# A gated delta rule over four chunks: state carried forward, or the queries carried back through it; level products in two or four quadrants of TensorE

## The chip, the cores and the metric

One Trainium2 chip; the program runs on all 8 cores, each with its own copy of the weights in HBM and its own data. There is no traffic between cores. The metric is the device time in microseconds (us) of the slowest core. Time before: 659.84 us, the median of 3 runs (659.5 to 661.09).

## The reference, cut to what matters

A transformer layer for 512 tokens of width 1024: RMSNorm, a combined projection, band attention (mixer A), a gated delta rule (mixer B), a gated merge with an output projection, and then a retrieval over 16384 single-neuron experts. Each core computes the 64 output tokens that are its own. What the change touches is mixer B, for 8 heads of 128 channels:

```python
k_beta, v_beta = k * beta[..., None], v * beta[..., None]
a_mat = where(tri_strict, (k_beta @ k.T) * decay, 0)          # per chunk
t_mat = triangular_solve(eye + a_mat, eye)                    # its inverse
u = t_mat @ v_beta
w = t_mat @ (k_beta * exp(g_cum))
attn_intra = where(tri_incl, (q @ k.T) * decay, 0)
def step(state, ...):                                         # over the chunks
    v_new = u_c - w_c @ state
    o = q_dec @ state + attn_c @ v_new
    state = state * exp(g_last) + k_dec.T @ v_new
```

The kernel takes chunks of 128 tokens, four of them, ending with the core's own 64 tokens. Of the outputs `o` only those of these 64 tokens (queries) are wanted.

## The kernel before, in words

Five engines run their own instruction streams: `pe` (TensorE), `dve` (VectorE), `act` (ScalarE), `pool` (GpSimd) and `sp` (DMA issues). Each is written out by hand, in order, and they meet by semaphores only (`Steps` counts named steps; `dve("P1_0")` in the TensorE stream is a wait for that VectorE step).

The 8 heads are worked through in 4 pairs, `core(p, f)` on TensorE (L910) and on VectorE (L1172). While pair p runs, TensorE's stream is filled with the projections of pair f = p + 1 (class `Front`, 46 units: eight each for k0, k1, v0 and v1, a unit being three 128x512 products in fp32r, and small ones for q, the gate, the sums and the merge gates); in the last pair with the band attention (class `Band`). `fill.go(n)` puts n units at a place of the stream; the tuple `after_gram, ... after_chunks` (L914) deals them out. VectorE does the short convolution of the next pair (`front.go(n)`, 18 taps and two key scalings, L1157 and L1162) between its own steps. ScalarE copies the projections out of their two PSUM banks, does the activations, and splits the weights; POOL makes the decay matrix, kbT (L424), and the weights' low parts; SP loads the weights in a fixed order.

A pair p has these stages, each for both heads x = 0, 1:

1. Keys turned (L930), Gram product (L938), and on VectorE: times decay (L1189, AT), masked halves (L1193), the first inverse TT (L1198).
2. Level 0: TT turned by a product with the identity (L949), copied (L1204). Keys turned are scaled twice, to kbe and kd (L1200, L1201); values turned (L957) and scaled to vb (L1207); L962 is the queries' product with the last chunk's keys.
3. Levels 1 to 5 (L964) double the size of the inverted diagonal blocks, from 2 to 64, in 64x64 halves of the four 128x128 matrices. A level is: A x T (L968), masked on VectorE to P (L1215); then P x T (L977) and T x P (L974), subtracted from T and TT on VectorE (L1221, L1222; at level 5 L1224, L1226). All are 64x64 products in fp32 (two TensorE instructions each). Half a of the rows (partitions 64a to 64a + 63) writes half a of the output, so the products alternate between two of the array's four quadrants. Head 0 comes first, then head 1, each with its own waits. Level 6 joins the halves with products in one quadrant (L985, L991).
4. w turned (L998, nwT L1243) and u (L923).
5. Chunks 0 to 3 forward: v_new = u + nwT's product with the state S (L1008), copied (L1250), kd times v_new (L1018), state updated (L1259, L1261); two handovers between TensorE and VectorE per chunk. At the last chunk the output is the state with the queries (L1011) plus attn (L1021).

After pair 3 a second phase (`finish`) computes the output projection and the expert retrieval with gathers by POOL's DMA queue.

## Time and profile before

| | us |
|---|---|
| median of 3 runs | 659.84 |
| profiled execution, its own time | 659.91 |
| its span (slowest of the 8 cores) | 658.1 |
| spans of the 8 cores | 646.0 to 658.1 |
| TensorE matmul busy | 506.8 (77%) |
| VectorE busy | 343.7 (52%) |
| GpSimd busy | 266.7 (41%) |
| ScalarE busy | 164.9 (25%) |

The profile shows one execution on the slowest core. The span runs from the first to the last instruction; the execution's own time has 1.8 us more around it. A row of a timeline merges neighbouring instructions of one line: start, length from the first start to the last end, and the count; "x16" for TensorE counts instructions, two for each fp32 product. "PE" is TensorE's matmuls, "DVE" VectorE, "ACT" ScalarE, "POOL" GpSimd. A TensorE instruction's length holds its latency; the pitch from start to start is what it occupies.

### The profile page before, as it was taken

Reading aid. Unit: us, or ns where it says so; the run is one execution under the profiler, and the core shown is the slowest. Engines: PE = TensorE matmul, PEld = TensorE weight load, DVE = VectorE, ACT = ScalarE, POOL = GpSimd, SP = SyncE. Lnnn points to the kernel's source line nnn. Section 1 sums busy time; section 2 is a strip of 40 time slices with the busy share of each in tenths; the row PEclk is TensorE's granted clock in tenths of the full one; section 3 lists DMA queues with packets and bytes.
Section 4 is the critical chain, followed back from the end, with each engine's and each line's share of the span. In section 5 each row is a group of like instructions: output and inputs, shape, how many; then the busy total and the mean of one; then the engine's idle time right before and its main releaser. Section 6 shows DMA issues by size and latency. Waiting matters only on the chain. (4 is left out here: it accounts for less than half of the span.)

```text
span 658.1 us, 10665 instructions; the slowest of 8 cores (646.0 to 658.1 us)
## 1 busy us (share of the span) xinstructions
PE 506.8 (77%) x4284; PEld 323.7 (49%) x4284; DVE 343.7 (52%) x791; ACT 164.9 (25%) x298; POOL 266.7 (41%) x219
## 2 busy tenths in 40 slices
PE   3696898999999999997999999881453526655566
PEld 1354577877888788776877854550111001000001
DVE  3754866547655765473332212167668466533443
ACT  2546601245134513453223232121001010000000
POOL 0530844106410543037232110047887878778000
PEclk9896989999999999997999999896785657565557
DMA  8623672306511551138503039959999999999992
GB/s 243 209 71 101 202 234 103 103 27 195 161 66 65 189 165 66 65 113 271 210 2 128 1 124 322 316 201 319 337 331 324 334 332 326 328 325 328 331 308 86
DMA packets 31729, 131.06 MB, mean 199 GB/s; under 512 B 4512, under 2 KB 5152, under 8 KB 27968
## 3 DMA queue, kind: packets, MB, share of 16 engines
q0 software_dynamic: 18432, 67.12, 30.8%
q1 hardware_dynamic: 13248, 63.25, 29.5%
q8 instruction: 35, 0.57, 0.3%
q14 instruction: 14, 0.11, 0.0%
HBM read 130.04 MB, written 0.31 MB: 198 GB/s over the span
## 5 line engine op out<-in xcount | busy, mean ns | idle before, releaser
L53 PE MATMUL ps<-h_lo,w_hi 128*128 128x512 f32 x192 | 89.9, 468 | 8.9 <-issue 4.3
L97 POOL TENSOR_TENSOR w_lo<-late,w_hi 128x1024 fp32r<-128x1024 f32 x24 | 58.6, 2453 | 85.6 <-ACT w_hi L91 65.1
L1550 PE MATMUL ps<-out_w,pf_spread 128*64 128x512 f32 x128 | 53.7, 962 | 47.1 <-DVE pf_spread L1737 25.4
L55 PE MATMUL ps<-h_hi,w_hi 128*128 128x512 f32 x192 | 77.0, 401 | 0.0
L54 PE MATMUL ps<-h_hi,w_lo 128*128 128x512 f32 x192 | 76.4, 398 | 0.0
L1726 DVE SCALAR_TENSOR_TENSOR pf_product<-late,pf_h_rows 128x1024 f32<-128x1024 f32 x32 | 39.1, 1228 | 46.7 <-DMA late<-in_down,pf_index 46.7
L1726 DVE SCALAR_TENSOR_TENSOR pf_product<-query_w,pf_h_rows 128x1024 f32<-128x1024 f32 x32 | 38.9, 1231 | 31.8 <-DMA query_w<-in_down,pf_index 31.7
L1550 PEld LDWEIGHTS ps<-out_w,pf_spread 128*64 128x64 f32 x128 | 10.0, 194 | 90.4 <-DMA out_w<-in_up,pf_index 46.7
L1550 PE MATMUL ps<-pf_up_rest,pf_spread 128*64 128x512 f32 x72 | 30.8, 976 | 29.7 <-DMA pf_up_rest<-in_up,pf_index 14.9
L53 PEld LDWEIGHTS ps<-h_lo,w_hi 128*128 128x128 f32 x192 | 37.1, 193 | 27.5 <-issue 15.1
L1467 POOL DMA_INDIRECT query_w<-in_down,pf_index x32 | 33.1, 1033 | 43.4 <-DVE pf_rest L1694 35.1
L55 PEld LDWEIGHTS ps<-h_hi,w_hi 128*128 128x128 f32 x192 | 36.7, 191 | 8.5
L424 POOL TENSOR_TENSOR mb_kbT<-mb_squares 128x512 f32<-128x512 f32 x8 | 11.9, 1501 | 70.8 <-DVE mb_squares L1162 70.8
L54 PEld LDWEIGHTS ps<-h_hi,w_lo 128*128 128x128 f32 x192 | 37.2, 194 | 5.2 <-issue 1.7
L1472 POOL DMA_INDIRECT out_w<-in_up,pf_index x32 | 36.3, 1134 | 8.6 <-issue 8.1
L1535 ACT ACTIVATE pf_gelu<-pf_dots 128x4 f32<-128x4 f32 (+2 forms) x18 | 3.7, 205 | 138.5 <-DVE pf_product L1726 138.5
L1467 POOL DMA_INDIRECT late<-in_down,pf_index x32 | 33.8, 1056 | 8.6 <-issue 8.6
L1215 DVE TENSOR_TENSOR mb_prod<-ps,c_masks 128x256 f32<-128x256 f32 x40 | 16.7, 422 | 34.8 <-PE ps L968 34.1
L1550 PEld LDWEIGHTS ps<-pf_up_rest,pf_spread 128*64 128x64 f32 x72 | 5.7, 196 | 54.8 <-DMA pf_up_rest<-in_up,pf_index 26.3
L1550 PE MATMUL ps<-late,pf_spread 128*64 128x512 f32 x56 | 20.0, 820 | 12.0 <-DMA late<-in_up,pf_index 10.5
L974 PE MATMUL ps<-mb_TT,mb_prod 64*64 64x64 f32 x640 | 27.0, 221 | 2.5 <-DVE mb_prod L1215 2.3
L1221 DVE TENSOR_TENSOR mb_T<-mb_T,ps 128x256 f32<-128x256 f32 x32 | 13.5, 421 | 29.5 <-PE ps L977 29.5
(271 smaller groups left out, 1007.9 us busy)
## 6 DMA issues: line engine op xcount, KB each, us to landing
late<-in_w_small SPq DMA_DIRECT2D x18, 1024.0 KB, 7.0
late<-in_w_kv SPq DMA_DIRECT2D x24, 512.0 KB, 8.6
late<-in_w_proj SPq DMA_DIRECT2D x3, 2048.0 KB, 9.4
mb_squares<-rows_dram SPq DMA_DIRECT2D x8, 512.0 KB, 8.2
out_w<-in_w_out SPq DMA_DIRECT2D x2, 2048.0 KB, 13.3
query_w<-in_w_query SPq DMA_DIRECT2D x2, 2048.0 KB, 25.7
late<-in_w_query SPq DMA_DIRECT2D x2, 2048.0 KB, 18.6
mb_x<-in_xT SPq DMA_DIRECT2D x4, 512.0 KB, 8.6
```

What stands on the lines that cost most here:

```text
L53: pe.matmul(out, w_hi, x_lo, start=first, stop=False)
L54: pe.matmul(out, w_lo, x_hi, start=False, stop=False)
L55: return pe.matmul(out, w_hi, x_hi, start=False, stop=last)
L97: pool.tensor_tensor(self.part(self.lo, m), self.part(self.raw, m), self.part(self.hi, m).bitcast(F32), ALU.subtract).then_inc(self.lo_mad ...
L424: pool.tensor_tensor(kbT[:, x], kT[:, x], rows[:, x, 0, :], ALU.mult).then_inc(done, 1)
L974: ins = pe.matmul(of(wide[x], 1)[half, m, :], prod[half, x, m, :], TT[half, x, m, :], start=True, stop=True)
L1215: dve.tensor_tensor(prod[:, x], of(low[x], 0), mask(l), ALU.mult).then_inc(done, 1)
L1221: dve.tensor_tensor(T[:, x], T[:, x], of(wide[x], 0), ALU.subtract).then_inc(done, 1)
L1467: pool.indirect_dma_start(down_slot(n), None, down_dram, rows(n)).then_inc(down_in[n % DOWN_RING], 16)
L1472: pool.indirect_dma_start(up_slot(n), None, up_dram, rows(n)).then_inc(up_in[n % UP_RING], 16)
L1550: ins = pe.matmul(ps[halves[half], bank, part], x, weights[:, columns[half]][:, part], start=first, stop=last)
L1726: dve.scalar_tensor_tensor(out=product[:, n % 2, :], in0=down_slot(n), scalar=1.0, in1=h_rows[:], op0=ALU.mult, op1=ALU.mult, accum_out=do ...
```

## The change

- `kd`, `kbe`, `vb`, `nwT`, `vn` and `S` go. Keys and values turned are copied unscaled (`k_rows`, `v_rows`). kT is kept in two places in turn, as it is now needed to the end of a pair.
- The chunks run from 3 to 0. What is carried is `asked` (128 channels x 64 queries per head): from it `met` (what the queries ask of a chunk's positions), `solved` (the inverse's product with it, scaled twice), whose product with `v_rows` adds to the output in PSUM, and with `k_rows` is taken from `asked`. Three handovers per chunk.
- The level products of head 1 are stored with their halves swapped at every other product, so that the two heads' products take all four quadrants; both heads come in one group, with one wait, and VectorE handles both in one operation.
- Where level 6 wrote the upper half of TT_whole, it now writes the lower half of T_whole, with the two heads in different quadrants.
- The fill units, the taps and the band's steps are dealt out anew.

```diff
+             + both([f"P{LEVELS}", f"T{LEVELS}"])
+             + [f"{s}{c}" for c in range(NT - 1, -1, -1) for s in ("met", "solved", "asked")
+                if (s, c) not in (("met", NT - 1), ("asked", 0))])
 dve_decay = Steps(sem("dve_decay"), ["x", "neg_abs", "e_plus_1", "neg_rate", "part", "rest", "corr", "log1p", "pos",
                                  "softplus", "g", "gc", "last_minus", "egc_cols", "cols", "begc_cols"])
 dve_band = Steps(sem("dve_band"), ["sc", "top", "inv"])
...
 causal = masks[:, LEVELS:LEVELS + 2, :].rearrange("p a i -> p (a i)").unsqueeze(1).to_broadcast([P, NT, P])
+both_turns = lambda n: ps[:, TURN[0]:TURN[1] + 1, P * n:P * n + OWN]
+lower_of = (SECOND, FIRST)
...
-    after_gram, after_turn, after_levels, after_whole, after_w, after_chunks = (
-        (5, (2, 2), [(3, 5)] * (LEVELS - 1), (3, 3), (2, 2), [(6, 5), (6, 5), (6, 4), (1, 6)]) if f is None else
-        (4, (1, 1), [(1, 2), (1, 4), (1, 2), (1, 2), (1, 2)], (1, 1), (2, 1), [(3, 3), (3, 2), (2, 2), (1, 2)]))
+    after_gram, after_turn, after_levels, after_whole, after_steps = (
+        (5, (2, 2), [(3, 5)] * (LEVELS - 1), (3, 3), (5, 4, 4, 4, 4, 4, 4, 4, 1, 3, 6)) if f is None else
+        (5, (2, 1), [(1, 2), (1, 3), (1, 2), (1, 2), (1, 2)], (2, 2), (2, 2, 2, 2, 2, 2, 2, 2, 1, 1, 0)))
...
-    for x in X:
-        dve(f"TT0_{x}")
-        for m, a, c, half in halves:
-            ins = pe.matmul(of(low[x], 0)[half, m, :], TT[half, x, m, :], masks[half, EYE, :], start=True, stop=True)
-        ins.then_inc(pe_core.sem, 1)
+    dve("TT0_1")
+    if p:
+        pe.wait_ge(act_tail.sem, act_tail.after("raw_1", p - 1))
+        pe.sem_inc(passed, 1)
+    for m, x, a, half, swapped in quadrants:
+        ins = pe.matmul(of(low[x], 0)[half, m, :], TT[swapped, x, m, :], masks[swapped, EYE, :], start=True, stop=True)
+        if m == NT - 1 and a == 1:
+            ins.then_inc(pe_core.sem, 1)
...
-        for x in X:
-            dve(f"T0_{x}" if l == 1 else f"TT{l - 1}_{x}")
-            for m, a, c, half in halves:
-                ins = pe.matmul(of(low[x], 0)[half, m, :], AT[half, x, m, half], T[half, x, m, :], start=True, stop=True)
-            ins.then_inc(pe_core.sem, 1)
+        dve("T0_1" if l == 1 else f"T{l - 1}")
+        for m, x, a, half, swapped in quadrants:
+            ins = pe.matmul(of(low[x], 0)[swapped, m, :], AT[half, x, m, half], T[half, x, m, :], start=True, stop=True)
+        ins.then_inc(pe_core.sem, 1)
         fill.go(after_levels[l - 1][0])
-        for x in X:
-            dve(f"P{l}_{x}")
-            for m, a, c, half in halves:
-                ins = pe.matmul(of(wide[x], 1)[half, m, :], prod[half, x, m, :], TT[half, x, m, :], start=True, stop=True)
-            for m, a, c, half in halves:
-                if l < LEVELS - 1 or a == 0:
-                    ins = pe.matmul(of(wide[x], 0)[half, m, :], TT[half, x, m, :], prod[half, x, m, :],
-                                    start=True, stop=True)
-            ins.then_inc(pe_core.sem, 1)
+        dve(f"P{l}")
+        for m, x, a, half, swapped in quadrants:
+            ins = pe.matmul(of(low[x], 0)[half, m, :], TT[swapped, x, m, :], prod[swapped, x, m, :],
+                            start=True, stop=True)
+        ins.then_inc(pe_core.sem, 1)
+        for m, x, a, half, swapped in quadrants:
+            if l < LEVELS - 1 or a == 1:
+                ins = pe.matmul(of(wide[x], 1)[swapped, m, :], prod[swapped, x, m, :], TT[swapped, x, m, :],
+                                start=True, stop=True)
+        ins.then_inc(pe_core.sem, 1)
...
-    for x in X:
-        dve(f"TT{LEVELS - 1}_{x}")
+    dve(f"T{LEVELS - 1}")
+    for x in X:
         for m in range(NT):
-            ins = pe.matmul(of(low[x], 0)[SECOND, m, :], AT[FIRST, x, m, SECOND], T[FIRST, x, m, :], start=True, stop=True)
+            ins = pe.matmul(of(low[x], 0)[lower_of[x], m, :], AT[FIRST, x, m, SECOND], T_whole[FIRST, x, m, FIRST],
+                            start=True, stop=True)
         ins.then_inc(pe_core.sem, 1)
...
+    dve(f"TT{LEVELS - 1}")
     for x in X:
         dve(f"P{LEVELS}_{x}")
         for m in range(NT):
-            ins = pe.matmul(of(wide[x], 0)[FIRST, m, :], prod[SECOND, x, m, :], TT_whole[SECOND, x, m, SECOND],
+            ins = pe.matmul(of(wide[x], 0)[SECOND, m, :], TT[lower_of[x], x, m, :], prod[lower_of[x], x, m, :],
...
-    for x in X:
-        dve(f"TT{LEVELS}_{x}")
-        for m in range(NT):
-            ins = pe.matmul(four(TURN[x])[:, m, :], kbe[:, x, m, :], TT_whole[:, x, m, :], start=True, stop=True)
+    gaps = iter(after_steps)
+    dve(f"T{LEVELS}_1")
+    for c in range(NT - 1, -1, -1):
+        if c < NT - 1:
+            dve(f"asked{c + 1}")
+            for x in X:
+                ins = pe.matmul(both_turns(2)[:, x, :], kT[:, x, of_chunk(c)], asked[:, x, :], start=True, stop=True)
+            ins.then_inc(pe_core.sem, 1)
+            fill.go(next(gaps))
+            dve(f"met{c}")
+        for x in X:
+            ins = pe.matmul(both_turns(0)[:, x, :], T_whole[:, x, c, :], (met if c < NT - 1 else attnT)[:, x, :],
+                            start=True, stop=True)
         ins.then_inc(pe_core.sem, 1)
-        fill.go(after_w[x])
-    for x in X:
-        u(0, x).then_inc(pe_core.sem, 1)
-    for c in range(NT):
+        fill.go(next(gaps))
+        dve(f"solved{c}")
+        if c:
+            for x in X:
+                ins = pe.matmul(both_turns(1)[:, x, :], k_rows[:, x, c, :], solved[:, 1, x, :], start=True, stop=True)
+            ins.then_inc(pe_core.sem, 1)
         for x in X:
-            if c:
-                dve(f"S{c - 1}_{x}")
-                state = S[:, x, c % 2, :]
-                pe.matmul(ps[:, (wide, low)[c % 2][x], 0:HD], nwT[:, x, c, :], state, start=False,
-                          stop=True).then_inc(pe_core.sem, 1)
...
-            if c + 1 < NT:
-                u(c + 1, x)
-        fill.go(after_chunks[c][0])
-        for x in X:
-            dve(f"vn{c}_{x}")
-            if c < NT - 1:
-                pe.matmul(ps[:, TURN[x], HD * (c % 2):HD * (c % 2) + HD], kd[:, x, c, :], vn[:, x, :],
-                          start=True, stop=True).then_inc(pe_core.sem, 1)
-            else:
-                pe.matmul(ps[:, wide[x], OUT], vn[:, x, :], attnT[:, x, :], start=False,
-                          stop=True).then_inc(pe_core.sem, 1)
-        fill.go(after_chunks[c][1])
+            ins = pe.matmul(ps[:, wide[x], OUT], v_rows[:, x, c, :], solved[:, 0, x, :], start=(c == NT - 1), stop=(c == 0))
+            if c == 0:
+                ins.then_inc(pe_core.sem, 1)
+        fill.go(next(gaps))
...
-        dve.tensor_tensor(TT[:, x], mask(EYE), prod[:, x], ALU.subtract).then_inc(done, 1)
-    for x in X:
-        dve.tensor_tensor(kbe[:, x], four(TURN[x]), head_col(x, BEGC), ALU.mult).then_inc(done, 1)
-        dve.tensor_tensor(kd[:, x], four(TURN[x]), head_col(x, ELAST), ALU.mult).then_inc(done, 1)
+        for half, swapped in zip(own_half, own_half[::-1] if x else own_half):
+            ins = dve.tensor_tensor(TT[swapped, x], mask(EYE)[half], prod[half, x], ALU.subtract)
+        ins.then_inc(done, 1)
+    for x in X:
+        dve.tensor_copy(k_rows[:, x], four(TURN[x])).then_inc(done, 1)
...
-        for x in X:
-            pe(f"AxT{l}_{x}")
-            dve.tensor_tensor(prod[:, x], of(low[x], 0), mask(l), ALU.mult).then_inc(done, 1)
+        pe(f"AxT{l}")
+        dve.tensor_tensor(prod[:], of_both(low, 0), mask(l).unsqueeze(1).to_broadcast([P, 2, NT, CH]), ALU.mult) \
+            .then_inc(done, 1)
+        front.go((0, 0, 0, 1, 1, 1)[l])
+        pe(f"TxP{l}")
+        if l < LEVELS - 1:
+            ins = dve.tensor_tensor(T[:], T[:], of_both(low, 0), ALU.subtract)
+        else:
+            for half in own_half:
+                ins = dve.tensor_tensor(T_whole[half, :, :, half], T[half], of_both(low, 0)[half], ALU.subtract)
+        ins.then_inc(done, 1)
+        pe(f"PxT{l}")
+        if l < LEVELS - 1:
+            ins = dve.tensor_tensor(TT[:], TT[:], of_both(wide, 1), ALU.subtract)
+        else:
+            for x in X:
+                half = lower_of[x]
+                ins = dve.tensor_tensor(TT[half, x], TT[half, x], of(wide[x], 1)[half], ALU.subtract)
+        ins.then_inc(done, 1)
...
-        front.go((0, 0, 3, 3, 0, 3)[l])
+        front.go((0, 1, 1, 2, 1, 1)[l])
...
-        dve.tensor_scalar(prod[SECOND, x], of(low[x], 0)[SECOND], -1.0, None, ALU.mult).then_inc(done, 1)
+        half = lower_of[x]
+        dve.tensor_scalar(prod[half, x], of(low[x], 0)[half], -1.0, None, ALU.mult).then_inc(done, 1)
+    front.go(1)
-        dve.tensor_copy(TT_whole[FIRST, x, :, SECOND], of(wide[x], 0)[FIRST]).then_inc(done, 1)
-    front.go(3)
-    for x in X:
-        pe(f"wT_{x}")
-        dve.tensor_scalar(nwT[:, x], four(TURN[x]), -1.0, None, ALU.mult).then_inc(done, 1)
+        dve.tensor_copy(T_whole[SECOND, x, :, FIRST], of(wide[x], 0)[SECOND]).then_inc(done, 1)
+    front.go(2)
...
+    for c in range(NT - 1, -1, -1):
+        if c < NT - 1:
+            pe(f"met{c}")
+            dve.tensor_tensor(met[:], both_turns(2), of_heads(ELAST, c).unsqueeze(2).to_broadcast([P, 2, OWN]),
+                              ALU.mult).then_inc(done, 1)
+            if f is None and c == 0:
+                band_scores(3)
+            front.go((1, 1, 0)[c])
+        pe(f"solved{c}")
+        dve.tensor_tensor(solved[:], both_turns(0).unsqueeze(1).to_broadcast([P, 2, 2, OWN]),
+                          of_heads(slice(BETA, BEGC + 1, BEGC - BETA), c).unsqueeze(3).to_broadcast([P, 2, 2, OWN]),
+                          ALU.mult).then_inc(done, 1)
+        front.go((3, 0, 1, 0)[c])
+        if f is None and c in (0, 1):
+            band_inverse(3 - c)
+        if c:
+            pe(f"asked{c}")
+            if c == NT - 1:
+                ins = dve.tensor_tensor(asked[:], qdT[:, p % 2], both_turns(1), ALU.subtract)
+                for x in X:
+                    ins = dve.scalar_tensor_tensor(out=asked[:, x, :], in0=asked[:, x, :], scalar=egl[:, p % 2, x, c:c + 1],
+                                                   in1=both_turns(1)[:, x, :], op0=ALU.mult, op1=ALU.subtract)
+            ins.then_inc(done, 1)
+            if f is None and c == NT - 1:
+                band_inverse(1)
+            if f is None and c == NT - 2:
+                band_scores(2)
+            front.go((0, 1, 1, 0)[c])
```

## Rows read from the trace of the kernel before

**Rows 1.** Stretch, length; busy PE, PEld, DVE, ACT, POOL (count); PEclk, DMA share, GB/s.
```profile
164.00:195.00 31.00, 30.83 (x558) 26.18 (x559) 18.36 (x44) 7.64 (x14) 10.85 (x7) 1.00 0.37 120
195.00:222.50 27.50, 27.11 (x195) 21.40 (x194) 15.41 (x31) 14.76 (x25) 5.66 (x8) 1.00 0.14 49
...
409.00:658.00 249.00, 136.59 (x516) 41.07 (x514) 128.81 (x365) 19.69 (x46) 139.73 (x128) 0.65 0.91 303
```

**Rows 2.** Waits of TensorE, 94 to 409 us: in total, times, longest.
```profile
PE ps L840 <- ACT mb_ovar L660: 4.8, 1, 4.8
...
PE ps L53 <- ACT mb_x L494: 1.7, 6, 0.4
```

**Rows 3.** Timeline (TensorE) and chain that ended last, at the end of the pairs.
```profile
406.91 1.03 PE L708 MATMUL ps<-late,o_a 128*64 128x512 f32 x4
...
411.54 8.27 DMA pf_place_of<-in_place_of
```

**Rows 4.** Timeline, level 2 of pair 1: start, length, engine, line, shape, count, [idle before].
```profile
169.64 1.15 PE L968 MATMUL ps<-mb_T,mb_AT 64*64 64x64 f32 x32
...
170.37 0.89 DVE L1215 TENSOR_TENSOR mb_prod<-ps,c_masks 128x256 f32<-128x256 f32 x2 [1.60 <-PE ps L968]
...
171.05 0.40 PE L54 MATMUL ps<-h_hi,w_lo 128*128 128x512 f32 x1
...
171.29 0.39 PE L55 MATMUL ps<-h_hi,w_hi 128*128 128x512 f32 x1
...
171.61 0.68 PE L974 MATMUL ps<-mb_TT,mb_prod 64*64 64x64 f32 x16
172.12 0.63 PE L977 MATMUL ps<-mb_prod,mb_TT 64*64 64x64 f32 x16
172.59 0.63 PE L974 MATMUL ps<-mb_TT,mb_prod 64*64 64x64 f32 x16
```

**Rows 5.** Timeline of TensorE: one quadrant (pair 1), then three at work (pair 3).
```profile
194.38 1.14 PE L985 MATMUL ps<-mb_T,mb_AT 64*64 64x64 f32 x16
...
359.42 0.65 PE L883 MATMUL ps<-mb_squares,mb_qa 64*64 64x512 f32 x2
359.44 0.67 PE L991 MATMUL ps<-mb_TT_whole,mb_prod 64*64 64x64 f32 x8
359.90 0.60 PE L883 MATMUL ps<-mb_squares,mb_qa 64*64 64x512 f32 x2
```

**Rows 6.** Timeline of TensorE: full-array products, pair 1.
```profile
162.68 0.56 PE L962 MATMUL ps<-mb_qT,mb_squares 128*128 128x64 f32 x4
...
208.11 0.38 PE L1008 MATMUL ps<-mb_S,h_full 128*128 128x128 f32 x2
...
208.55 0.39 PE L1008 MATMUL ps<-mb_S,h_full 128*128 128x128 f32 x2
```

**Rows 7.** Timeline of VectorE, 129 to 160 us (chunks of pair 0, start of pair 1).
```profile
129.98 2.30 DVE L1157 SCALAR_TENSOR_TENSOR mb_x<-mb_x,c_conv 128x511 f32<-128x511 f32 x3
...
149.94 0.29 DVE L1250 COPY mb_vn<-ps 128x128 f32<-128x128 f32 x1 [0.15 <-PE ps L1008]
150.14 3.29 DVE L1157 SCALAR_TENSOR_TENSOR mb_squares<-mb_x,c_conv,mb_squares 128x511 f32<-128x511 f32 x3
155.57 1.51 DVE L1189 TENSOR_TENSOR mb_AT<-ps,late 128x512 f32<-128x512 f32 x2 [2.13 <-PE ps L938]
157.00 1.73 DVE L1193 TENSOR_TENSOR mb_prod<-mb_AT,c_masks 64x256 f32<-64x256 f32 x4
...
159.44 0.68 DVE L1200 TENSOR_TENSOR h_full<-ps,mb_cols 128x512 f32<-128x512 f32 x1
```

**Rows 8.** Timeline of TensorE, start of pair 1.
```profile
153.48 1.09 PE L930 MATMUL ps<-ident,mb_squares 128*128 128x128 f32 x8
154.41 1.95 PE L938 MATMUL ps<-mb_kbT,mb_squares 128*128 128x128 f32 x16
```

**Rows 9.** DMA issues: KB each, median us to landing.
```profile
late<-in_w_kv SPq DMA_DIRECT2D x24, 512.0 KB, 8.6
```

More of the change, by code:

```diff
@@ L182, in mixers @@
         TT = sb("TT", [P, 2, NT, CH])
-        TT_whole = sb("TT_whole", [P, 2, NT, P])
+        T_whole = sb("T_whole", [P, 2, NT, P])
         rms = AT[:, 0].rearrange("p m i -> p (m i)")
-        vb, kbe, kd = (h_full[:, 2 * n:2 * n + 2, :].rearrange("p x (m e) -> p x m e", e=HD) for n in range(3))
-        nwT = h_full[:, 6:8, :].rearrange("p x (m i) -> p x m i", i=P)
-        vn = sb("vn", [P, 2, HD])
-        S = sb("S", [P, 2, 2, HD])
+        v_rows, k_rows = (h_full[:, 2 * n:2 * n + 2, :].rearrange("p x (m e) -> p x m e", e=HD) for n in range(2))
+        kT_of = (squares[:, 2:4, :], h_full[:, 4:6, :])
+        asked = sb("asked", [P, 2, OWN])
+        met = sb("met", [P, 2, OWN])
+        solved = sb("solved", [P, 2, 2, OWN])
         o_raw = sb("o_raw", [P, 2, OWN])
@@ L257, in mixers @@
                         both(["turn_k"]) + both(["gram"]) + both(["T0"]) + both(["turn_v"]) + both(["attn"])
-                        + both([f"{s}{l}" for l in range(1, LEVELS + 1) for s in ("AxT", "TxP")] + ["wT"])
-                        + both([f"{s}{c}" for c in range(NT - 1) for s in ("v_new", "state")])
-                        + both([f"v_new{NT - 1}", "out"]))
+                        + [f"{s}{l}" for l in range(1, LEVELS) for s in ("AxT", "TxP", "PxT")]
+                        + both([f"{s}{LEVELS}" for s in ("AxT", "TxP")])
+                        + [f"{s}{c}" for c in range(NT - 1, -1, -1) for s in ("met", "solved", "asked")
+                           if (s, c) not in (("met", NT - 1), ("asked", 0))] + both(["out"]))
         pe_tail = Steps(sem("pe_tail"), ["sums_o"])
@@ L297, in mixers @@
                          both(["A", "A0", "TT0"])
[L298 to L302 removed]
+                         + both(["k_rows", "T0", "v_rows", "attn"])
+                         + [f"{s}{l}" for l in range(1, LEVELS) for s in ("P", "T", "TT")]
+                         + both([f"P{LEVELS}", f"T{LEVELS}"])
+                         + [f"{s}{c}" for c in range(NT - 1, -1, -1) for s in ("met", "solved", "asked")
+                            if (s, c) not in (("met", NT - 1), ("asked", 0))])
         dve_decay = Steps(sem("dve_decay"), ["x", "neg_abs", "e_plus_1", "neg_rate", "part", "rest", "corr", "log1p", "pos",
@@ L317, in mixers @@
         own_half = [slice(CH * a, CH * a + CH) for a in (0, 1)]
+        both_turns = lambda n: ps[:, TURN[0]:TURN[1] + 1, P * n:P * n + OWN]
+        quadrants = [(m, x, a, own_half[a], own_half[a ^ x]) for m in range(NT) for x in X for a in (0, 1)]
         FIRST, SECOND = own_half
+        lower_of = (SECOND, FIRST)
         of_chunk = lambda m: slice(m * P, m * P + P)
@@ L1206, in core @@
                     pe(f"turn_v_{x}")
-                    dve.tensor_tensor(vb[:, x], four(TURN[x]), head_col(x, BETA), ALU.mult).then_inc(done, 1)
+                    dve.tensor_copy(v_rows[:, x], four(TURN[x])).then_inc(done, 1)
                 for x in X:
```

63 lines of the change are left out of this document (11 added, 52 removed).

## The prediction

> **What bounds the kernel now.** I read first the busy times by stage [rows 1], in which the three stretches are the level stage of pair 1, its chunk stage, and all that follows the pairs. TensorE is busy 30.83 of 31.0 us in the first and 27.1 of 27.5 us in the second, at a granted clock of 1.00, while VectorE is busy for 18.4 and 15.4 us. Second, who TensorE waited for from 94 to 409 us [rows 2]: 4.8 us once in the last pair and 1.7 us in six pieces are among the largest. So from 94 us on TensorE's own instruction stream sets the time, and the fill (projections of the next pair, or the band attention) covers the waits of the pair's chain. Third, what comes after [rows 3]: the last projection starts at 406.91 us, and of the next phase's small loads, issued behind it, the one from 411.54 us takes 8.27 us to land; the following 249 us are 91% DMA by the busy share [rows 1]. None of that is touched and its start hangs on the end of the pairs, so each us saved ahead of 409 us is a us of the span. The span is 658.1 us in an execution that took 659.91 us; the median of the three runs is 659.84 us, so the sum is made against 659.9 us.
>
> **The quadrants.** What a level product costs is seen in three rows. With two quadrants in use, the 16 instructions of one head (8 products, an fp32 product being two) take 172.59 - 172.12 = 0.47 us to the next group, 8 in each quadrant, 58 ns each [rows 4]. With one quadrant (level 6) 16 instructions span 1.14 us, of which the last one's 0.22 us is latency: 0.92 / 15 = 61 ns each [rows 5]. So a quadrant takes an instruction every 58 to 61 ns, whatever the other does. In the last pair three quadrants are seen at work together: two 64x512 products of the band (L883) start at 359.42 us and eight instructions of L991, in a third quadrant, start beside them from 359.44 us and keep 58 ns [rows 5]. Hence with four quadrants 32 instructions should take 8 x 58 = 0.47 us in place of 0.93 us. Bounds: at best that halving, at worst no gain (0.93 us stays); I take the halving, since three of the four are shown.
>
> Groups of 32 in a pair: the turned identity product (L949) once, L968 five times, L974 five times, L977 five times (in level 5 it has one quadrant per head, and the heads now run beside each other), level 6's L985 once. That is 17 x 0.47 = 8.0 us. L991's two heads also fall in different quadrants, but the second waits for its own VectorE step: 0.3 of 0.47 us. Together 8.3 us per pair.
>
> **The chunks.** Out go 32 full-array products per pair (wT 8, u 8, nwT with the state 6, the state with qd 2, kd with vn 6, vn with attn 2), 64 instructions; four start in 208.55 - 208.11 = 0.44 us, 110 ns each [rows 6]. In come 28 (T_whole 8, k_rows 6, v_rows 8, kT 6), 56 instructions with 64 moving columns. Nearest row: L962, also 128x128 weights and 64 columns: 4 in 0.56 us, (0.56 - 0.28) / 3 = 0.095 us each [rows 6]; the other end is 110 ns. 7.0 - 5.3 = 1.7 us saved per pair (0.9 us at the other end). With the quadrants: 10.0 us less TensorE work per pair, 40 us in all.
>
> **VectorE.** Out: two of four 0.68 us row scalings (kbe, kd become one copy [rows 7]) and the two of nwT, of the same size. Two heads in one operation turn 2 x 0.42 us [rows 4] into about 0.68 us, thirteen times. In: four 64-partition subtractions for TT0 in place of two, 0.43 us each, as 64x256 (1.73 / 4) costs what 128x256 (0.89 / 2) does [rows 4, 7]. Net -1.4 - 1.4 - 2.1 + 0.9, about -4 us. The level and chunk stages alone hold 33.8 us of it now [rows 1], a pair about 42, so 38 us in a pair of some 62 us: it does not become the bound by its sum. By its order it can, and that is where gain is lost.
>
> **New waits, per pair.** With less TensorE work between two handovers, the same fill covers less:
> (a) Level, product to P. Now from the end of L968 (169.64 + 1.15 = 170.79 us) to the next step's start are 0.82 us of fill [rows 4], and the second head's product ends 0.47 us after that end. Both heads in one operation: 0.05 + 0.68 + about 0.1 us for the semaphore = 0.83 us. Nothing to 0.15 us per level; 0.5 us per pair.
> (b) Start of a pair. The three v1 taps (3.3 us [rows 7]) follow the last chunk step on VectorE, and TensorE's work between shrinks to v_rows 0.4, turn_k 0.93 and gram 1.7 us, some 3.1 us [rows 8]. The Gram scaling then starts at 3.4 us, and with 1.51 + 1.73 us [rows 7] and four subtractions (1.7 us) TT0 is ready at 8.3 us. TensorE is there at 3.1 us, five fill units of 0.7 us (three products of 0.24 us [rows 4]) and 0.3 us of sums later, 6.9 us, plus 0.1 us for the semaphore. 1.2 us.
> (c) Two k1 taps (between 2.3 x 2/3 = 1.5 and 3.3 x 2/3 = 2.2 us [rows 7]; I take the slower) now stand ahead of "solved3" on VectorE, which needs another 0.42 us; TensorE has T_whole's product and two units, 1.9 us: 0.9 us.
> (d) ScalarE's copying of v0 out of its bank. Already TensorE waits up to 0.4 us for it [rows 2], and less TensorE work now lies ahead of it: between 0.4 us and 1.3 us (its copy and activation, twice a 0.6 us step); 0.8 us.
> (e) The other chunk handovers: three per chunk instead of two. One is 0.3 us of latency [rows 6], 0.29 to 0.42 us of VectorE [rows 4, 7] and a semaphore, 0.8 to 1.0 us, under two units of 1.4 us. A tap (1.1 us) put in between still fits, as the next result is 1.9 us away. Without this cover each of the 11 would cost 0.9 us. 0.6 us for what does not fit.
> Sum 4.0 us for pairs 0 to 2. Pair 3 has five units where the others have two, so (a), (c), (d) and (e) vanish there: 1.2 us of (b), 0.4 us in the band's chains, and the one 4.8 us wait (for ScalarE's mb_ovar [rows 2]) grows by the 0.5 us that L949 gives up: 2.1 us.
>
> The weight loads, POOL's low parts and the q tiles keep their places in their queues. POOL is busy 16.5 of 58.5 us [rows 1], so a pair of 62 us leaves them covered by TensorE's other work; with that cover gone each late weight load would cost TensorE its landing, 8.6 us [rows 9]. I take nothing.
>
> **Sum.** 3 x (10.0 - 4.0) + (10.0 - 2.1) = 25.9 us. 659.9 - 25.9 = **634 us**.
>
> A rule of the Trainium skill speaks against this. TensorE: Matmul & The Clock Gate, Part 3 (The mechanism), says of matmuls in different tiles that they are in strict order: "MATMULs are pc-monotone in start AND end". An fp32 product's second instruction needs its own quadrant again, so in strict order the next quadrant's product would wait behind it, and four quadrants would give what two give. By that rule the 8.3 us per pair are nothing. The trace disagrees here: the second instructions of L883 start at 359.90 us, after eight later instructions of L991 [rows 5].
>
> **Rivals.**
> *Four quadrants give no more than two* (the change doesn't do what it says). For it: no row shows four at once, and four need an instruction, loads included, every 7 ns, where the rows show one every 15 ns for long. Against it: rows 5. Then only the 1.7 us per pair is saved, (a) to (d) remain for the most part (3 us, since the fuller TensorE covers some), and the merging of heads costs the overlap of one head's VectorE step with the other's products: +1.3 us per pair, **665 us**, slower. It turns slower where the quadrants give under 1.3 us of their 8.3 us. 8%. (The page's rule above, were it to hold, leads to this case.)
> *VectorE's order costs more than I count.* Waits double, 8 us in pairs 0 to 2 and 4 in the last: 659.9 - 40 + 28 = **648 us**. For it: taps are 1 us pieces, VectorE runs strictly in order, and one late step shifts all behind it. Against it: 38 us of work in 62. 17%.
> *Hardly any wait shows*, since the fill was re-dealt over the handovers: 3 us in all, **623 us**. 10%. For it: only 0.17 and 0.4 us in which TensorE is not busy in the two stages now; against it: (b) and (c) are plain sums.
> Some mixture that ends within 0.3% of before: 3%.
>
> **Numbers.** The forecast has 62%, with 628 to 641 us as its own range. Over it: low 623, from the last rival; high 652, the 648 us case and 4 us for quadrants that keep 65 ns in place of 58. Left out are the no-gain case and the outer tails. About 0.3% (2 us) is what a measurement of this kernel can tell from no change. Faster 0.62 + 0.17 + 0.10 less a little = 0.88, same 0.03, slower 0.09.
>
> **What would show it.** Right: L949, L968, L974 and L977's successors each take about 0.6 us for 32 instructions (last start 0.42 us after the first) instead of 1.15 us; a pair takes 62 to 63 us instead of 68; VectorE steps wait less for TensorE, and TensorE shows waits of about 1 us on TT0 and on "solved3"; the phase after the pairs keeps its 249 us. Wrong: groups of 32 that still take 1.1 us; waits of TensorE on VectorE in every chunk step; a granted clock under 1.00 in the level stages; a wait for weights at the head of a pair.

## The result, and the profile after

The changed kernel takes 644.33 us (median of 4 runs, 642.85 to 648.94) where the kernel before takes 659.67 us beside it: a ratio of 0.976, 95% interval 0.972 to 0.980, 15 us faster. That is inside the range (623 to 652), but 10 us short of the forecast of 634. The profiled execution took 642.85 us, its slowest core's span is 641.1 us (core 2; the rows of before are from its own slowest core, 5).

L numbers from here on are the changed kernel's: A x T is L971, T x P L976, P x T L981 (level 6: L989, L997), VectorE's P L1216, the chunk products L1007 to L1022. (The section on the kernel before has two names the wrong way round: there T x P is L977 and P x T L974.)

The timeline of TensorE, a level of pair 1, answers to [rows 4]:

```profile
173.37 0.69 PE L971 MATMUL ps<-mb_T,mb_AT 64*64 64x64 f32 x32
...
174.57 0.40 PE L55 MATMUL ps<-h_hi,w_hi 128*128 128x512 f32 x1
174.97 0.69 PE L976 MATMUL ps<-mb_prod,mb_TT 64*64 64x64 f32 x32
175.45 1.13 PE L981 MATMUL ps<-mb_TT,mb_prod 64*64 64x64 f32 x32
176.51 1.11 PE L773 MATMUL ps<-h_tail,late 128*128 128x68 f32 x8
```

A x T and T x P now take 0.69 us for 32 instructions, the last one's 0.22 us included, in place of 1.15 [rows 4]. P x T still takes 1.13. TensorE's waits from 94 to 395 us, answering to [rows 2] (in total, times, longest):

```profile
PE ps L846 <- ACT mb_ovar L666: 5.4, 1, 5.4
PE ps L981 <- issue: 4.1, 1, 4.1
PE ps L53 <- ACT mb_x L500: 3.8, 3, 1.3
PE ps L976 <- issue: 3.6, 1, 3.6
PE ps L952 <- ACT mb_ovar L669: 1.6, 2, 0.8
PE ps L907 <- ACT mb_x L609: 1.2, 2, 0.9
PE ps L952 <- DVE mb_TT L1200: 0.8, 1, 0.8
...
PE ps L976 <- DVE mb_prod L1216: 0.3, 1, 0.3
```

Two kinds of row are new. The named ones are small beside the old wait of 4.8 us, now 5.4: 1.3 us once a pair for ScalarE, 0.8 us at the turned product (L952). The other two are "issue": TensorE stands for 3.6 us in pair 1 and 4.1 us in pair 2, inside or ahead of a level group, and no semaphore ended it. All eight cores have stalls in the level stages of pairs 1 and 2, the longest of each stage 1.6 to 4.1 us. In 10 of the 16 stages the longest is such an unnamed one, 1.7 to 4.1 us. In the other 6 it is a second kind, 1.6 to 2.8 us long, which core 2 hardly shows (0.3 us): the wait for P, while VectorE is still busy with a tap of the convolution. Core 7, pair 2:

```profile
238.87 2.41 POOL L97 TENSOR_TENSOR w_lo<-late,w_hi 128x1024 fp32r<-128x1024 f32 x1
238.98 2.84 DVE L1159 SCALAR_TENSOR_TENSOR mb_x<-mb_x,c_conv 128x510 f32<-128x510 f32 x1
...
241.75 0.68 DVE L1216 TENSOR_TENSOR mb_prod<-ps,c_masks 128x512 f32<-128x512 f32 x1
...
242.57 0.70 PE L976 MATMUL ps<-mb_prod,mb_TT 64*64 64x64 f32 x16 [2.55 <-DVE mb_prod L1216]
```

The tap takes 2.84 us beside POOL's splitting of a weight (L97), where the next one takes 0.73 us. A mean over the 16 stages gives 2.1 us without a releaser and 1.0 us for VectorE; in the kernel before they are 0.3 and 0.6 us.

The windows around the first unnamed stall of core 2 (length; busy PE, PEld, DVE, ACT, POOL; PEclk, DMA share, GB/s), and of the stages (the chunks and the phase after the pairs answer to [rows 1]):

```profile
159.00:162.00 3.00, 3.00 (x68) 2.66 (x64) 1.87 (x3) 0.42 (x2) 0.00 (x0) 1.00 0.85 203
162.00:164.00 2.00, 1.27 (x14) 0.69 (x10) 0.69 (x1) 0.00 (x0) 0.00 (x0) 1.00 0.90 280
164.00:166.00 2.00, 0.00 (x0) 0.00 (x0) 0.00 (x0) 0.00 (x0) 0.75 (x1) 0.98 0.90 352
166.00:168.00 2.00, 1.12 (x33) 1.12 (x35) 0.08 (x1) 0.00 (x0) 2.00 (x3) 0.50 0.28 104
168.00:170.00 2.00, 2.00 (x30) 1.80 (x28) 1.06 (x2) 0.00 (x0) 2.00 (x3) 0.50 0.02 6
170.00:172.00 2.00, 2.00 (x6) 1.59 (x5) 2.00 (x2) 0.00 (x0) 2.00 (x1) 0.50 0.00 0
```

```profile
157.30:185.00 27.70, 22.83 (x439) 18.57 (x441) 13.34 (x21) 4.68 (x10) 7.19 (x6) 0.88 0.36 117
185.00:213.50 28.50, 28.49 (x270) 22.16 (x262) 15.47 (x32) 15.79 (x25) 5.07 (x4) 1.00 0.18 60
394.70:641.10 246.40, 135.84 (x516) 44.06 (x516) 128.29 (x366) 19.92 (x46) 142.37 (x128) 0.67 0.92 306
```

The DMA engines are 0.90 busy while TensorE stands, the stall ends as they fall idle, and then the granted clock is 0.50 (1.2 GHz in place of 2.4) for more than 6 us (3 to 4 behind the second stall): a stall costs twice, by its length and by the half speed behind it. Behind stalls of both kinds the clock is so for 3 to 10 us, in 14 of the 16 stages. The chunk stage is full (28.49 of 28.5 us), and the phase after the pairs is as long as before (246 against 249 us).

### The profile page after: what moved, and what is told of

It is laid out like the page before. It is cut to its first block and busy times, and to the rows that moved or that the text cites. A ratio compares the mean times of both kernels' runs of the same rounds, so it can differ in the third digit from the quotient of the medians.

```text
span 641.1 us, 10458 instructions; the slowest of 8 cores (629.7 to 641.1 us)
## 1 busy us (share of the span) xinstructions
PE 483.9 (75%) x4252; PEld 303.9 (47%) x4252; DVE 326.5 (51%) x715; ACT 164.8 (26%) x298; POOL 265.6 (41%) x219
## 5 line engine op out<-in xcount | busy, mean ns | idle before, releaser
L97 POOL TENSOR_TENSOR w_lo<-late,w_hi 128x1024 fp32r<-128x1024 f32 x24 | 57.9, 2425 | 82.1 <-ACT w_hi L91 62.4
L1564 PE MATMUL ps<-out_w,pf_spread 128*64 128x512 f32 x128 | 49.2, 893 | 38.4 <-DVE pf_spread L1751 22.1
L54 PE MATMUL ps<-h_hi,w_lo 128*128 128x512 f32 x192 | 77.9, 406 | 0.0
L1481 POOL DMA_INDIRECT query_w<-in_down,pf_index x32 | 37.4, 1169 | 45.2 <-DVE pf_rest L1708 35.8
L1564 PE MATMUL ps<-pf_up_rest,pf_spread 128*64 128x512 f32 x72 | 30.6, 969 | 28.5 <-DVE pf_spread L1751 14.2
L1481 POOL DMA_INDIRECT late<-in_down,pf_index x32 | 35.5, 1110 | 9.8 <-issue 9.4
L1486 POOL DMA_INDIRECT out_w<-in_up,pf_index x32 | 34.5, 1079 | 11.6 <-issue 9.1
L1216 DVE TENSOR_TENSOR mb_prod<-ps,c_masks 128x512 f32<-128x512 f32 x20 | 13.8, 692 | 39.1 <-PE ps L971 39.1
L422 POOL TENSOR_TENSOR late<-late,mb_cols 128x512 f32<-128x512 f32 x8 | 9.2, 1168 | 47.9 <-DMA late<-rows_dram 27.2
L91 ACT CAST w_hi<-late 128x1024 fp32r<-128x1024 f32 x24 | 25.1, 1049 | 2.3 <-DMA late<-in_w_kv 2.3
L981 PE MATMUL ps<-mb_TT,mb_prod 64*64 64x64 f32 x576 | 21.8, 224 | 4.1 <-issue 4.1
```

Source lines behind the costliest of these rows:

```text
L54: pe.matmul(out, w_lo, x_hi, start=False, stop=False)
L91: act.copy(self.part(self.hi, m), self.part(self.raw, m)).then_inc(self.hi_made.sem, 1)
L97: pool.tensor_tensor(self.part(self.lo, m), self.part(self.raw, m), self.part(self.hi, m).bitcast(F32), ALU.subtract).then_inc(self.lo_mad ...
L422: pool.tensor_tensor(decay[:, x], gc[:, x], col(2 * f + x, GC), ALU.subtract).then_inc(done, 1)
L981: ins = pe.matmul(of(wide[x], 1)[swapped, m, :], prod[swapped, x, m, :], TT[swapped, x, m, :], start=True, stop=True)
L1216: dve.tensor_tensor(prod[:], of_both(low, 0), mask(l).unsqueeze(1).to_broadcast([P, 2, NT, CH]), ALU.mult) \
```

## The experiments

Besides the time, the trace gives the length of a pair: from the first A x T of pair 1 to that of pair 2, median of eight cores, and the longest stall: a wait of TensorE in the level stage of pair 1 or 2 with or without a named releaser, other than the one of 1.3 us for ScalarE. "Held" is the third experiment's edit. Differences under 0.4% in time are within the intervals. The edits are shown shortened.

```
                                 time     ratio to before,      pair 1    longest stall in a
                                 us       95% interval          us        pair 1/2 level stage
before                           659.7    -                     68.6      0 to 1.9
changed                          644.3    0.976 (0.972-0.980)   68.2      1.6 to 4.1
P x T ahead of T x P             644.7    (one run)             67.8      1.5 to 4.0
P x T in four quarters           642.2    0.970 (0.967-0.972)   66.8      1.7 to 4.6
levels only                      659.5    0.996 (0.993-0.999)   72.0      1.5 to 4.8
changed, held                    633.6    0.958 (0.955-0.960)   62.4      none over 1
held, P x T in four quarters     628.0    0.952 (0.949-0.956)   60.9      none over 1
before, held                     656.1    0.993 (0.989-0.996)   68.0      none over 1
levels only, held                643.8    0.976 (0.973-0.980)   65.4      none over 1
held, head by head               644.7    0.977 (0.973-0.981)   64.9      none over 1
only the weights held            640.1    0.963 (0.956-0.970)   62.6      0 to 1.4
only the rows held               647.7    0.973 (0.963-0.982)   65.4      1.4 to 2.9
held, four, gate unit first      633.9    0.949 (0.942-0.955)   60.5      none over 1
the same, unit behind sums       628.4    0.950 (0.946-0.955)   60.4      none over 1
```

(The medians of three rows were taken on a chip where the kernel before was slower too: compare ratios.)

**1. Why does P x T not gain? The two groups change places.**

```
   dve(f"P{l}")
+  for ... in quadrants: wide[x], 1 [swapped] <- prod[swapped], TT[swapped]   # P x T
   for ... in quadrants: low[x], 0 [half] <- TT[swapped], prod[swapped]       # T x P
-  for ... in quadrants: wide[x], 1 [swapped] <- prod[swapped], TT[swapped]   # P x T
```

> In each level the group P x T is issued ahead of the group T x P; the products, their quarters and their banks stay. In the changed kernel T x P (first) takes 0.69 us to its last start and P x T (second) 1.13 us, 32 instructions each. Theory A (P x T only has the two diagonal quarters: its operands and its output lie in the same half): P x T stays at 1.1 us though it now comes first, and T x P at 0.7 us though second. Rival B (the second group in a row lacks instructions that were fetched and queued ahead, whatever its quarters): the two figures change places with the order, P x T 0.7 and T x P 1.1 us. Both expect 644 us, 642 to 648, and neither tells of the total.

Timeline, a level of pair 0 (P x T is L977 here, T x P L981):

```profile
106.90 1.09 PE L977 MATMUL ps<-mb_TT,mb_prod 64*64 64x64 f32 x30
107.78 0.27 PE L981 MATMUL ps<-mb_prod,mb_TT 64*64 64x64 f32 x2
107.80 0.25 PE L977 MATMUL ps<-mb_TT,mb_prod 64*64 64x64 f32 x2
107.86 0.66 PE L981 MATMUL ps<-mb_prod,mb_TT 64*64 64x64 f32 x30
108.45 0.77 PE L773 MATMUL ps<-h_tail,late 128*128 128x68 f32 x5
```

P x T comes first and still needs 0.93 us to its last start, T x P comes second and needs 0.52; over all cores and levels the medians are 0.93 and 0.52 us (0.91 and 0.48 in the old order). So it isn't the place in the stream. The code says why: L981 (of the changed kernel) reads partitions `swapped` and writes to `swapped`. Both heads' products lie on the diagonal of the array, two quadrants for 32 instructions, while L971 and L976 read one half and write `half` or `swapped`, which are all four. Theory A holds. The rows also show T x P starting at 107.78 us, ahead of two instructions of P x T that were issued before it.

**2. P x T in four quadrants.** Its result may lie in the other half, if VectorE moves it back.

```
-  wide[x], 1 [swapped, m] <- prod[swapped], TT[swapped]                      # levels 1 to 4
+  wide[x], 1 [half, m] <- prod[swapped], TT[swapped]
-  dve.tensor_tensor(TT[:], TT[:], of_both(wide, 1), ALU.subtract)
+  dve.tensor_tensor(TT[:, 0], TT[:, 0], of(wide[0], 1), ALU.subtract)
+  for half, swapped in zip(own_half, own_half[::-1]):
+      ins = dve.tensor_tensor(TT[swapped, 1], TT[swapped, 1], of(wide[1], 1)[half], ALU.subtract)
```

> P x T of the second head writes to the other half, so that in levels 1 to 4 its 32 instructions lie in all four quarters; VectorE's subtraction for T transposed then takes three instructions instead of one (half of them across halves). Theory A (quarters): the group takes 0.7 us instead of 1.13, 0.44 x 4 levels x 4 pairs = 7 us less, of which VectorE's longer step gives a little back where the next T x P waits for it: 638 us, 635 to 642. Rival B (supply of instructions): the group stays at 1.0 to 1.1 us, and the time at 644 us or above it by VectorE's added work, 643 to 649.

```profile
175.47 0.69 PE L976 MATMUL ps<-mb_prod,mb_TT 64*64 64x64 f32 x32 [0.74 <-DVE mb_prod L1216]
175.96 0.68 PE L981 MATMUL ps<-mb_TT,mb_prod 64*64 64x64 f32 x32
176.57 1.11 PE L773 MATMUL ps<-h_tail,late 128*128 128x68 f32 x8
```

P x T, second in a row, falls to 0.68 us: theory A again. But the time, 642.2 us, is only 2 to 4 us under the changed kernel's, not 7: the unnamed stalls grew, from 2.1 to 2.5 us in the mean level stage.

**3. Held loads: where do the stalls come from?** In the changed kernel SP issues the next weights (w_kv, 2 MB) and four broadcasts of rows (1.5 MB) in one burst, from 144.9 to 159.7 us before pair 1's stall, and it is in flight in the first half of the levels. Two small tiles (2 MB) stand behind it in SP's order, but go out only from 177.7 us, as SP waits for their buffers. All but the first piece of weights and two of the broadcasts are held back:

```
-  w.load(sp, f + 1); rows_of(f); small.load(sp, 4 * f + 2); small.load(sp, 4 * f + 3)
+  w.load(sp, f + 1, pieces=(0,)); rows_of(f)                         # the gc rows alone
+  sp.wait_ge(pe_core.sem, pe_core.after("AxT3", f - 1))
+  w.load(sp, f + 1, pieces=(1,)); small.load(sp, 4 * f + 2)
+  sp.wait_ge(pe_core.sem, pe_core.after(f"PxT{LEVELS - 1}", f - 1))
+  w.load(sp, f + 1, pieces=(2,)); small.load(sp, 4 * f + 3); w.load(sp, f + 1, pieces=(3,))
+  other_rows_of(f)
```

> SP holds the second to fourth piece of the next weights, two of the small ones and the broadcasts of the other rows back until the levels of the pair are half done, or done; the sum of bytes stays. Theory E (in pairs 1 and 2 the fetch of instructions stands behind that burst of transfers, so that TensorE stops for 3 to 4 us with no releaser and its clock is at half for about 3 us after): the stalls of over 2 us in the level stages of pairs 1 and 2 go, and the half clock with them, 3 to 5 us per pair in two pairs, less what a weight that comes late costs: 638 us, 635 to 641. Rival F (the denser levels outrun the fetch whatever the other queues do): the stalls stay, 644 us, 642 to 648. Rival G (the held pieces come late for the next pair's projections): a new wait for weights of up to 8 us in some pair, and 646 us or more.

633.6 us, 12 us under the changed kernel by the two ratios (1.84% of 660), twice what theory E put on it (638 us, 635 to 641). TensorE's waits, 94 to 395 us:

```profile
PE ps L855 <- ACT mb_ovar L675: 5.4, 1, 5.4
PE ps L53 <- ACT mb_x L509: 3.8, 3, 1.3
PE ps L961 <- ACT mb_ovar L678: 1.6, 2, 0.8
PE ps L916 <- ACT mb_x L618: 1.2, 2, 0.9
...
PE ps L961 <- DVE mb_TT L1209: 0.8, 1, 0.8
```

Both "issue" rows are gone, the named waits are the same to 0.1 us, and the granted clock is 1.00 in the level stages of pairs 1 and 2. No weight comes late: theory E, not F or G. What was starved is seen in the DMA queues from 151.9 to 164.6 us. The changed kernel:

```profile
q1 hardware_dynamic: 852, 2.56, 65.4%
q14 instruction: 2, 0.02, 0.6%
```

and with held loads:

```profile
q1 hardware_dynamic: 216, 0.38, 15.7%
q8 instruction: 2, 0.03, 1.0%
q14 instruction: 2, 0.02, 0.5%
```

The page of the profile has 34 transfers of 0.56 MB in q8, 16 KB each. With held loads two of them fall in this stretch, in the changed kernel none: its q8 rests from 151.9 to 164.7 us, while the level stage issues faster than any other. And the one that comes then, in the stretch from 164.6 to 165.8 us, is in 1.2 us before TensorE starts again (at 166.88 us):

```profile
q8 instruction: 1, 0.02, 5.0%
```

The same holds for every unnamed stall. In pairs 0 to 2 of the changed kernel the eight cores have 16 of over 0.5 us, and each ends 1.2 to 1.6 us after a block of q8 is in; so do all 5 of the kernel before, and all 62 of experiments 1 and 2, "levels only" and "only the rows held". So TensorE waited for its next block of instructions there, and holding the transfers back removes it. The stalls for VectorE's P go with the same edit, but in the changed kernel they end 3.4 to 4.7 us after a block, and VectorE is busy through them: they are not the fetch's. With the weights later, POOL's L97 runs beside other taps, and the slowest tap of a level stage takes 1.6 us and not 2.8. What each of the two kinds is worth was not forced apart. The Trainium skill, Runtime: NRT & Kernel Launch, Instruction fetch mechanics, says that each engine's stream is refilled in 16 KiB blocks over a DMA queue of its own, and that dispatch is slower than the filling, so that the fetch is hidden. The block size agrees with q8's rows; "hidden" does not hold here, at 3.6 and 4.1 us of standing.

**4. Which of the held transfers?**

> The changed kernel, with only the weights held back (three pieces of the next w_kv block and two small tiles, 3.5 MB per pair); the broadcasts of the rows (1 MB) go out early as before. Theory E1 (it is the volume in flight in the level stage that delays the fetch, and the weights are most of it): no stall of over 2 us, 634 us, 632 to 638, as with both held. Rival E2 (the broadcasts, whose packets are written from one row to 128 partitions, hold the fetch up): the stalls of pairs 1 and 2 stay, 640 us or more.

> The changed kernel, with only the second pair of broadcasts (1 MB) held until the levels are done; the weights go out at once, ahead of them. Theory E1: the weights' burst is still there in the first half of the levels, the stalls stay for the most part: 642 us, 639 to 646. Rival E2: they go, 634 us, 632 to 638.

Of the 3.5 MB of the first text the two small tiles (2 MB) were not in flight in the level stage anyway; what leaves it there is 1.5 MB of weights, against 1 MB of rows in the second. Weights alone held: no stall over 1 us on seven cores, one of 1.4 us on the eighth, and 62.6 us per pair, as with both. Rows alone held (core 5, 94 to 395 us):

```profile
PE ps L981 <- issue: 2.8, 1, 2.8
PE ps L981 <- DVE mb_prod L1221: 2.3, 1, 2.3
PE ps L986 <- issue: 1.6, 1, 1.6
```

The stalls stay, but shorter: 65.4 us per pair, halfway from 68.2 to 62.4. The unnamed ones fall from 2.1 us in the mean level stage to 1.0, and to 0.2 with the weights held; those for VectorE's P do not (1.8 us, from 1.0). Rival E2, by which holding the rows would be enough, is out, and E1 fits: each part of the burst adds to the delay. That it is the volume alone is not shown, as the two parts differ in kind and order too. The two times have wide intervals, so the pairs' lengths decide here.

**5. The parts of the change, with and without held loads.** "Levels only" is the kernel before with the changed kernel's level loops and their steps on VectorE; chunks, state and fill stay. "Head by head" turns the order of `quadrants` to `for x in X for m in range(NT) for a in (0, 1)`.

> The kernel before with the level products of the changed one in their quarters, and the chunks run forward as before, with the state. Theory A (only A x T, T x P and the turned product come to four quarters, 6.2 us per pair by the 0.46 us that a group of 32 saves; the chunks' reversal brings about 1.5 us per pair): 650 us, 647 to 654. Rival C (the reversed chunks' handovers and the waits of the start eat what the chunks save, and the levels alone give all the gain): 644 us or less, 638 to 646. Rival D (most of the gain is the reversal's): 654 us or more. Where the stall without a named releaser of 3 to 4 us in the level stages of pairs 1 and 2 comes from the denser levels, it is here too, with half the clock after it; where it comes from the new chunk code, it is not.

> The kernel before, with nothing but the held loads. It has few stalls without a releaser (none to two of 1.6 to 1.9 us per core). Theory E (the fetch only falls behind where the stream is dense): 657 us, 654 to 660; the held loads bring the changed kernel 12 us and this one 0 to 4. Rival I (held loads bring the same 12 us whatever the kernel, through less contention in the transfers): 650 us or less.

> The kernel before with the levels in four quarters and the held loads, chunks still forward. Per pair ten groups of 32 at 0.46 us less (4.6 us), less 1.4 us for the wait at the turned product and 0.5 to 1 for the heads that no longer cover each other's VectorE step: 2.4 us per pair under the kernel before with held loads. Theory A with E (without held loads the stalls and the half clock ate this): 647 us, 644 to 651, against 657 without the quarters. Rival D (the quarters bring nothing on the path, the reversal all): 655 us or more.

> The changed kernel with held loads, but each group of products in the order of its heads, so that only two quarters are at work at a time: A x T, T x P and the turned product then take 0.93 us to the last start in place of 0.48, eleven groups a pair. Theory A: 0.45 x 11 = 5 us per pair come back, 20 us: 653 us, 649 to 656. Rival J (VectorE's steps or the handovers bound the levels, so the quarters are worth less): 640 to 648 us.

Levels only gave 659.5 us, a time in rival D's range ("654 us or more"), but not by its cause: held, the same kernel gives 643.8 (just under the 644 to 651 expected), and the kernel before held 656.1. So the levels are worth 0.993 - 0.976 = 1.6%, 11 us, and all but 2.5 us of that was eaten: a pair grew from 68.6 to 72.0 us, with stalls of 1.5 to 4.8 us in each level stage. In 8 of the 16 stages the longest was one for VectorE's P, as three taps run in a row ahead of it in this kernel. Held loads bring the kernel before 5 us (2 to 7 by the interval), not 12: theory E, not I; a sparser stream has less to lose. Head by head the groups of 32 took 0.76 us, not the 0.93 expected: where the first head's quadrants run out, the second head's, which are the other two, have already begun. So it undoes 0.28 us per group rather than 0.46, and 644.7 us is in rival J's range without being its cause: no new wait on VectorE appeared.

With held loads the pairs are undisturbed, and the gain can be split. TensorE's time in pair 1 by line, from each instruction's start to the next one's, median of eight cores (summed from the trace; a wait counts for the line ahead of it):

```
us                                before   levels only   changed     (all three held)
turned product                      1.08          0.62      0.62
A x T                               5.64          3.82      3.12
T x P                               5.09          2.72      2.46
P x T                               4.96          5.21      4.80
level 6                             2.14          2.11      1.78
chunk products                      6.84          6.84      6.08
sums of the norm, wait behind it    0.51          1.82      1.15
turned v, attn                      1.68          1.92      1.24
fill, keys, gram                   40.03         40.39     41.15
a pair                             67.97         65.45     62.40
```

The rest of the change brings 0.976 - 0.958 = 1.9%, 12 us, as much as the levels. Of its 3.05 us per pair the chunk products themselves are 0.8 us; 1.7 us come from the level lines (with their waits) and 1.35 us from the waits at the norm's sums and the turned values, and the fill lines give back 0.8 us. Which of its edits brings these, the dealing out of fill and taps or the smaller VectorE steps, no run separates.

**6. Two waits taken away.** From held loads and P x T in four quadrants (628.0 us), the fill units are put elsewhere: the gate's first unit ahead of the first value unit, `["g0", "v0", "v0", "g1", ...]`, and then also one unit from ahead of `sums_o(p - 1)` to behind it.

> The held loads and P x T in four quarters together. P x T's group took 0.46 us in four quarters and 0.91 in two, and without held loads the gain of that shrank to 4 us of 7, since the stalls in the level stages grew. Theory A with E (the two causes are separate, and the stalls are the transfers' doing): no stall of over 1 us in pairs 1 and 2, the whole 0.45 x 16 = 7 us comes through, 626.5 us, 624 to 630. Rival F (a denser stream outruns the fetch in any case): stalls of 1 to 4 us come back in the level stages, 630 to 634 us. Rival H (VectorE's three instructions for T transposed are on the path): no stalls, new waits on VectorE at T x P, 630 to 634 us.

> Held loads and P x T in four quarters, and in TensorE's list of fill units the gate's first unit (16 products, 1 us) comes ahead of the first value unit instead of behind the second. In the three pairs with such fill TensorE waits 1.3 us there for ScalarE to copy the key projection out of its bank. Theory K (a unit of another bank in between covers most of that wait): the wait falls to 0.3 us, 3 us less than the 628.0 us of held loads with four quarters, a ratio of 0.948 to the kernel before, 625 us, 623.5 to 626.5. Rival L (ScalarE copies the gate's bank ahead of the keys, or what follows is late instead): the wait comes back elsewhere, 628 us.

> Held loads, P x T in four quarters and the gate's unit first, and one fill unit (0.7 to 0.8 us) moved from ahead of the sums for the outputs' norm to behind them, where TensorE waits 0.8 us for ScalarE in pairs 1 to 3 ahead of the turned product. Theory M (the unit covers that wait, and the two covers add up): 0.7 x 3 = 2 us less than the kernel with the gate's unit first; with that at 0.9485 of the kernel before (its interval is wide) a ratio of 0.945, and a pair of 60.0 us from A x T to A x T in place of 60.6. Rival N (what one wait gives back another takes, as when the gate's unit came first: 1.3 us of wait went and the pair shortened by 0.3): 60.5 us per pair, and no change.

Held with four quadrants came out at 628.0 us, 1.5 us less per pair, without stalls: A with E, near the expected 626.5. The gate's unit removed the 1.3 us wait, yet a pair shortened by 0.4 us only (60.9 to 60.5), and the unit behind the sums took it to 60.4: TensorE then waits 0.8 us for VectorE's TT instead of ScalarE. Rival L and rival N: VectorE and ScalarE stand right behind, and the next wait takes over (with the gate's unit first, also two of 0.5 us for VectorE's mb_T_whole). The three ratios, 0.952, 0.949 and 0.950, are not told apart; they are 16 to 18 us under the changed kernel.

## Why the prediction came out as it did

- **Four quadrants: right where they are in use.** Groups in four quadrants take 0.477 us from first to last start, median over all cores; 0.47 was predicted. "MATMULs are pc-monotone in start AND end" (the Trainium skill, TensorE: Matmul & The Clock Gate, Part 3 (The mechanism)) doesn't hold in these rows either: L981 starts at 107.78 us ahead of L977's last two.
- **The step that failed first: "17 groups x 0.47".** I counted P x T among the groups that gain. It reads and writes one half, so its 4 groups of 32 stay at two quadrants (level 5's group, now of 16, went from one quadrant to two as counted: 0.44 us). That is about 2 us of the 8.3 per pair, 8 us in all, and experiment 2 gets 1.5 of the 2 us back. The level products' rows fell by 18.91 - 12.78 = 6.1 us per pair. The diff says it, in one index.
- **The second: "weight loads, POOL, queues ... I take nothing".** I looked at whether the loads land in time, and they do. What they hold up is TensorE's own instructions, whose blocks of 16 KB come late in q8. Held loads give the changed kernel 1.84% and the kernel before 0.72%, so the change adds 1.1%, 7 us. I named the clock under 1.00 in the level stages as a sign of being wrong, and it was 0.50 for 3 to 10 us in 14 of the 16 level stages of pairs 1 and 2.
- **Chunks: the term was mis-sized.** 6.84 to 6.08, 0.8 us per pair for 1.7. The before side was right (7.0); the 56 new instructions cost 109 ns each and not 95. The other end that I gave, 0.9 us, was the right one; the row with 64 columns that I took had only four instructions.
- **Waits: fewer and elsewhere.** On core 2 (a) is 0.3 us once in 300 us, but on other cores up to 2.8 us once in a stage, behind a tap beside L97: 1.0 us in the mean stage for 0.5, and gone with held loads; (b) 0.8 us, for 1.2, and for ScalarE in two pairs of three; (c) and (e) never; (d) 1.3 us, for 0.8, the upper end. Held, the sum is some 2 us per pair for 4.0. The wait before the band's part grew from 4.8 to 5.4 us (0.5 predicted).
- **Sum.** Held, before against changed, is 0.993 - 0.958 = 3.5%, 23 us, and a pair takes 62.4 us ("62 to 63"). That comes near 25.9 partly by luck: per pair the gain from P x T and the chunks was over-sized by 3 us, and the waits against it by about 2. With the 7 us of added stalls the ratios give 16 us, and the times 15.3. So the result lies in the range because the range was wide enough for a cost that the sum did not have.
- **Rivals.** Not "four give no more than two". VectorE's order is a small part at most: 644 us looks like its 648, and its kind of wait is there on most cores, but at 1.0 us in the mean level stage against 0.6 before, where the unnamed stalls rose from 0.3 to 2.1 us.

## What to carry to other kernels

Before counting a tiled product as faster, write down for each group which partitions it reads and which it writes: the pair is its quadrant, and a product whose result returns to its operand's half stays on the diagonal. Where a change makes TensorE's stream denser, look for "issue" gaps under a burst of loads, see whether each ends just after a block of the instruction queue, and spread the burst out or move it; here that was worth 12 us beside the 15 of the change itself. Read the waits on all cores, as the slowest one showed only one of two kinds. And test a part of a change with such a disturbance taken away, since the levels alone seemed to be worth 2.5 us in place of 11.

## What the runs showed of the hardware

- Products of 64x64 issued to four quadrants keep 58 ns per instruction and quadrant after a first step of 0.11 us, 15 ns over all of them: 0.477 us for 32, in more than 150 groups of each line.
- A quadrant's queue doesn't hold the others up: head by head, 16 instructions on the diagonal and then 16 off it took 0.76 us and not 0.93.
- TensorE stood for up to 4.1 us with its operands ready while the DMA engines were 0.90 busy with weights and rows, started again 1.2 to 1.6 us after the next 16 KB block of q8 was in (83 stalls of 83 over 0.5 us, in pairs 0 to 2 of six kernels), and then mostly ran at a granted clock of 0.50. The same bytes issued later caused no stall.
- A tap of VectorE took 0.73 us by itself (128x509) and 2.84 us (128x510) beside POOL's L97 of 2.41 us.
